# Other places and another order for the weights that land early in a two-layer trunk

**Profile.** The page is one execution under the profiler, slowest core; times in us unless marked ns, Lnnn a source line. Parts: engine busy times, 40 slices in busy tenths (PEclk is TensorE's granted clock), DMA queues, the critical chain, the costliest instruction groups (busy, mean ns, idle before and its releaser), DMA issues.

```text
span 808.2 us, 18204 instructions
## 1 busy us (share of the span) xinstructions
PE 776.5 (96%) x7765; PEld 571.9 (71%) x7765; DVE 372.8 (46%) x722; ACT 293.4 (36%) x584; POOL 71.2 (9%) x96
## 2 busy tenths in 40 slices
PE   8999899999999999999998999999999999999895
PEld 7965779999999999997587986545455545433331
DVE  5788878666666564568787672101010101010110
ACT  7477646555445353445955322110110101010100
POOL 3650020000000000000002310001001000100002
PEclk9999999999999999999998999999999999999998
DMA  9705234555568856251342579999999999999994
GB/s 322 237 2 168 56 106 152 161 180 172 168 188 225 223 144 188 67 165 52 135 159 83 221 306 425 424 424 399 418 419 411 412 411 425 400 426 410 424 423 133
DMA packets 88139, 207.42 MB, mean 257 GB/s; under 512 B 6016, under 2 KB 72320, under 8 KB 75776
## 3 DMA queue, kind: packets, MB, share of 16 engines
q1 hardware_dynamic: 85488, 201.80, 66.9%
q0 software_dynamic: 2000, 3.67, 2.4%
q10 hardware_dynamic: 576, 0.87, 0.4%
HBM read 202.66 MB, written 3.67 MB: 255 GB/s over the span
## 4 chain that ended last, share of the span: by engine, by line
PE 72%; DMA 15%; DVE 8%; SPq 2%; issue 2%; ACT 1%; POOL 0%; ACTq 0%; DVEq 0%; POOLq 0%
PE ps L2682 16%; PE ps L743 12%; PE ps L745 11%; PE ps L744 11%; DMA extra<-in_expert_gate_dram 9%; PE ps L2698 6%; DMA late<-in_expert_down_dram 5%; PE ps L2283 2%; DVE wlo L1526 2%; SPq L872 2%; PE ps L2343 1%; DMA raw<-in_w_in_dram 1%; PE ps L2404 1%; PE ps L2730 1%; PE ps L2302 1%
## 5 line engine op out<-in xcount | busy, mean ns | idle before, releaser
L743 PE MATMUL ps<-uhi,whi 128*128 128x272 f32 (+2 forms) x576 | 168.7, 293 | 0.5 <-DVE wlo L1526 0.5
L745 PE MATMUL ps<-uhi,wlo 128*128 128x272 f32 (+2 forms) x576 | 165.6, 287 | 0.0
L744 PE MATMUL ps<-ulo,whi 128*128 128x272 f32 (+2 forms) x576 | 165.1, 287 | 0.0
L1526 DVE TENSOR_TENSOR wlo<-raw,whi 128x1024 fp32r<-128x1024 f32 (+2 forms) x106 | 132.3, 1265 | 45.6 <-ACT whi L1078 44.0
L1078 ACT ACTIVATE whi<-raw 128x1024 fp32r<-128x1024 f32 (+2 forms) x106 | 112.2, 1079 | 58.7 <-PE ps L745 53.5
L743 PEld LDWEIGHTS ps<-uhi,whi 128*128 128x128 f32 (+1 forms) x576 | 107.8, 187 | 4.1 <-issue 2.2
L744 PEld LDWEIGHTS ps<-ulo,whi 128*128 128x128 f32 (+1 forms) x576 | 108.1, 188 | 0.5
L745 PEld LDWEIGHTS ps<-uhi,wlo 128*128 128x128 f32 (+1 forms) x576 | 107.9, 187 | 0.0
L2682 PE MATMUL ps<-extra,xs 128*32 128x352 f32 x1120 | 85.3, 459 | 2.2 <-DMA extra<-in_expert_gate_dram 1.9
L2071 DVE SCALAR_TENSOR_TENSOR hact<-sg,slotg,ps 128x352 f32<-128x352 f32 x20 | 10.5, 577 | 157.6 <-PE ps L2682 157.6
L2682 PEld LDWEIGHTS ps<-extra,xs 128*32 128x32 f32 x1120 | 42.1, 110 | 43.9 <-issue 8.8
(11 more groups left out here) (349 smaller groups left out, 1195.1 us busy)
## 6 DMA issues: line engine op xcount, KB each, us to landing
raw<-in_expert_up_dram SPq DMA_DIRECT2D x15, 1408.0 KB, 25.7
extra<-in_expert_up_dram SPq DMA_DIRECT2D x14, 1408.0 KB
extra<-in_expert_gate_dram SPq DMA_DIRECT2D x14, 1408.0 KB, 21.4
late<-in_expert_gate_dram SPq DMA_DIRECT2D x14, 1408.0 KB
raw<-in_expert_down_dram SPq DMA_DIRECT2D x8, 1536.0 KB, 27.0
raw<-in_ffn_w_gate_dram SPq DMA_DIRECT2D x11, 1024.0 KB, 5.3
raw<-in_ffn_w_up_dram SPq DMA_DIRECT2D x11, 1024.0 KB, 5.3
raw<-in_ffn_w_down_dram SPq DMA_DIRECT2D x8, 1408.0 KB, 7.0
```

The costliest lines, as they stand in the source:

```text
L743: pe.matmul(dst, wh, xh, start=start, stop=False, skip_group_check=True)
L744: pe.matmul(dst, wh, xl, start=False, stop=False, skip_group_check=True)
L745: return pe.matmul(dst, wl, xh, start=False, stop=stop, skip_group_check=True)
L1526: dve.tensor_tensor(placed(wlo, s, src), src, placed(whi, s, src).bitcast(F32), ALU.subtract).then_inc(lo_done, 1)
```

**Old kernel.**

| what | before |
|---|---|
| median of 3 runs | 809.53 us |
| profiled execution, span | 808.2 us |
| TensorE matmuls busy | 776.5 us (96%) |
| VectorE, ScalarE busy | 372.8 us, 293.4 us |
| DMA engines busy in the last 16 of 40 slices | 9 tenths or more, but for the last (4) |
| HBM read | 202.66 MB |
| chain that ended last | PE 72%, DMA 15%, DVE 8% |

**Computes.**

```python
for l in range(DEPTH):
    u = rmsnorm(h, norm_mix_g[l])
    cq, ckv, kr, xr, gt = jnp.split(u @ w_in[l], SPLITS, axis=-1)
    att = mla_mixer(cq, ckv, kr, ...)
    rnn = rglru_mixer(xr, gt, ...)
    mix = jnp.concatenate([rmsnorm(att, ...), rmsnorm(rnn, ...)], axis=-1)
    h = h + mix @ w_out[l]
    u = rmsnorm(h, norm_ffn_g[l])
    if l % 2 == 0:
        h = h + (silu(u @ w_g) * (u @ w_u)) @ w_d
    else:   # gates: softmax of the two largest router logits, 0 elsewhere
        for e in range(8):
            y = silu(u @ w_g[e]) * (u @ w_u[e])
            h = h + (gates[:, e:e+1] * y) @ w_d[e]
return h[:, N_META:]
```

**Modification.**

`raw` slots become narrower (2,304 instead of 3,072 elements), and the two rings become one with pieces of 1,024 instead of 1,536. So the first input weights land as two loads, and each column block of the dense down weights as three loads and three splits instead of one and two. The room goes to expert places: fourteen, with three spares that are filled during the second layer's mixer, three places in `raw`, three in the ring's room, two in `late`, one at the end, and two passing places that are used once. The first expert's down chunks are loaded ahead of the second expert's gate chunks. The tokens of the first expert have a tensor of their own (`xs0`), as the passing place lies elsewhere. The arithmetic is the same.

```diff
 RAW = 4
+LAND = 2304
 SLOT = 3072
 SPL = 4
-PIECE = 1536
+PIECE = 1024
 GC = 256
 QUART = FE // 4
 TOK = 32
 CAPS = (3, 2, 3, 2, 3, 2, 3, 2)
 ORDER_OF = (0, 1, 5, 2, 6, 3, 7, 4)
-EXTRA = 4
-SPARE, LATE, END, TEMP = RAW + EXTRA, RAW + EXTRA + 1, RAW + EXTRA + 3, RAW + EXTRA + 4
-PLACES = TEMP + 1
+SPARES, IN_RAW, IN_RING = 3, 3, 3
+RAW_PLACE, RING_PLACE = SPARES, SPARES + IN_RAW
+LATE = RING_PLACE + IN_RING
+END, TEMP, TEMP2 = LATE + 2, LATE + 3, LATE + 4
+PLACES = TEMP2 + 1
...
-PER_MIX = 12
+PER_MIX = 13
...
+DN_ROWS = [(0, 8), (8, 15), (15, FC)]
+N_UP = 2 * (FF // GC)
+N_DN = len(DN_ROWS) * KD
+MIX0 = [0, PER_MIX + N_UP + N_DN]
+SPLIT0 = [0, MIX_SPLIT + 2 * N_UP + N_DN]
...
-PLACE = [SPARE, 0, 1, 2, 3, 4, 5, TEMP, 6, 7, LATE, LATE + 1, END]
-FIRST = len(PLACE)
-HELD = [None] * FIRST
-for _n in range(N_PASS):
-    if len(PLACE) < N_PASS and PLACE[_n] != TEMP:
-        HELD.append(_n)
-        PLACE.append(PLACE[_n])
-TURN = [PLACE[:_n].count(PLACE[_n]) + 1 for _n in range(N_PASS)]
+LOADS = [*range(8), *range(12, 16), *range(8, 12), *range(16, N_PASS)]
+OPENING = {0: 0, 1: 1, 2: 2, 3: TEMP, 4: TEMP2, 5: RAW_PLACE, 6: RAW_PLACE + 1, 7: RING_PLACE + 2, 8: RAW_PLACE + 2,
+           9: RING_PLACE + 1, 10: RING_PLACE, 11: LATE, 12: LATE + 1, 15: END}
+PLACE, TURN, HELD, _use = [None] * N_PASS, [0] * N_PASS, [None] * N_PASS, 0
+for _at, _n in enumerate(LOADS):
+    if _at in OPENING:
+        PLACE[_n] = OPENING[_at]
+    else:
+        while PLACE[_use] in (TEMP, TEMP2):
+            _use += 1
+        PLACE[_n], HELD[_n] = PLACE[_use], _use
+        _use += 1
+    TURN[_n] = PLACE.count(PLACE[_n])
...
-        raw = sb("raw", [P, RAW, SLOT])
-        ring = ExitStack()
-        whi = sb("whi", [P, SPL, PIECE], F32R, to=ring)
-        wlo = sb("wlo", [P, SPL, PIECE], F32R, to=ring)
-        ring.close()
-        extra = sb("extra", [P, EXTRA, SLOT])
-        spare_slot = sb("spare_slot", [P, SLOT])
+        raw = sb("raw", [P, RAW, LAND])
+        other = ExitStack()
+        ring = sb("ring", [P, SPL, 2, PIECE], F32R, to=other)
+        other.close()
+        extra = sb("extra", [P, IN_RING, SLOT])
+        spare_slot = sb("spare_slot", [P, SPARES, SLOT])
...
+        temp = sb("temp", [P, 2 * FE], to=other)
...
+        temp2 = sb("temp2", [P, SLOT], to=first)
...
         def expert_slot(s):
 
-            if s < RAW:
-                return raw[:, (MOE0 + s) % RAW, :]
-            if s < SPARE:
-                return extra[:, (1, 3, 0, 2)[s - RAW], :]
-            return {SPARE: spare_slot[:, :], LATE: late[:, 0, :], LATE + 1: late[:, 1, :], END: end[:, :], TEMP: temp[:, :]}[s]
-
-        def tile_of(i, g):
-
-            at = TOK * (TILES0[i] + g)
-            return slice(at, at + TOK)
+            if s < SPARES:
+                return spare_slot[:, s, :]
+            if s < RING_PLACE:
+                at = SLOT * (s - RAW_PLACE)
+                return raw[:, :, :].rearrange("p a n -> p (a n)")[:, at:at + SLOT]
+            if s < LATE:
+                return extra[:, s - RING_PLACE, :]
+            return {LATE: late[:, 0, :], LATE + 1: late[:, 1, :], END: end[:, :], TEMP: temp[:, :], TEMP2: temp2[:, :]}[s]
...
+            early = list(range(SPARES))
+
             def first_chunk():
 
-                to, src = expert_chunk(SPARE, "gate", 0, 0)
-                sp.dma_start(to, src).then_inc(expert_in[SPARE], 16)
+                n = early.pop(0)
+                to, src = expert_chunk(PLACE[n], "gate", n, 0)
+                sp.dma_start(to, src).then_inc(expert_in[PLACE[n]], 16)
...
-                    if l and j == WO:
+                    if l and j in (WO - 1, WO, PER_MIX - 1):
                         first_chunk()
...
+            for u in range(N_DN):
+                n = FF0 + N_UP + u
+                m, part = divmod(u, 3)
+                k0, k1 = DN_ROWS[part]
+                freed(n, need_lo=FFS0 + (2 * (N_UP + u - RAW + 1) if u < RAW else 2 * N_UP + u - RAW + 1))
+                sp.dma_start(slot_of(n, k1 - k0, P), dsrc[:, k0:k1, m * P:(m + 1) * P]).then_inc(landed[n % RAW], 16)
...
-            for n in range(1, N_PASS):
+            for n in LOADS[SPARES:]:
                 what, i = WEIGHTS[n // 4]
-                if n <= RAW:
-                    freed(n, need_lo=MOES0 + 2 * (n - RAW))
-                elif n < FIRST:
-                    if PLACE[n] in (RAW, RAW + 1):
-                        freed(n, need_filled=B[1, "wo", 5].ready())
-                    elif PLACE[n] < LATE or PLACE[n] == TEMP:
-                        freed(n, need_filled=B[1, "wo", KD - 1].ready())
-                    elif PLACE[n] == LATE:
-                        freed(n, need_filled=B["ht", 1, 1].ready())
-                    elif PLACE[n] == END:
-                        sp.wait_ge(out_done, 16)
-                else:
+                if HELD[n] is not None:
                     sp.wait_ge(chunk_used, HELD[n] + 1)
+                elif PLACE[n] == TEMP:
+                    sp.wait_ge(filled, B[1, "rnvar"].ready())
+                elif PLACE[n] == TEMP2:
+                    sp.wait_ge(filled, B[1, "o", 2].ready())
+                elif PLACE[n] < RING_PLACE:
+                    sp.wait_ge(lo_done, MOES0 - 4 + 2 * (PLACE[n] - RAW_PLACE))
+                elif PLACE[n] < LATE:
+                    sp.wait_ge(filled, B[1, "wo", (7, 6, 4)[PLACE[n] - RING_PLACE]].ready())
+                elif PLACE[n] == LATE:
+                    sp.wait_ge(filled, B["ht", 1, 1].ready())
+                elif PLACE[n] == END:
+                    sp.wait_ge(out_done, 16)
...
+                        k0, k1 = DN_ROWS[part]
+                        if part == 0:
+                            pe.wait_ge(emptied[b.bank], b.emptied(m // 4))
+                        q = dense_block(b, FFS0 + 44 + 3 * m + part, range(k0, k1), P, 0, dense_in, row0=k0,
+                                        start=part == 0, stop=part == 2)
+                        q.then_inc(filled if part == 2 else down_used, 1)
+
+                    pe.wait_ge(alo_done, 5)
+                    down(0, 0)
+                    pe.wait_ge(alo_done, 9)
+                    down(0, 1)
+                    down(1, 0)
                     pe.wait_ge(alo_done, 12)
-                    for m in range(KD):
-                        i, q = divmod(m, 4)
-                        if m >= 2:
-                            b = B["dn", q]
-                            pe.wait_ge(emptied[b.bank], b.emptied(i))
+                    down(0, 2)
+                    for m in range(1, KD):
+                        if m > 1:
                             down(m, 0)
-                        down(m, 1).then_inc(filled, 1)
+                        down(m, 1)
+                        down(m, 2)
```

More of the change, by code:

```diff
@@ L219 @@
 W_IN_COLS = [(0, QL), (QL, KVL + ROPE), (XR0, GC), (XR0 + GC, GC), (XR0 + DH2, GC), (XR0 + DH2 + GC, GC)]
-CHUNK_OF_IN = [0, 1, 2, 3, 6, 7]
-UQ, UKV, WO = 4, 5, 8
+CHUNK_OF_IN = [0, 2, 3, 4, 7, 8]
+UQ, UKV, WO = 5, 6, 9
 W_IN_PIECES = [(0, m * P, P) for m in range(QC)] + [(1, 0, P), (1, P, P), (1, KVL + ROPE - QKH, QKH)]
@@ L512, in build @@
         onehot = sb("onehot", [P, 2, SLOTS], F32R, to=moe)
-        xs = sb("xs", [P, KD, SLOTS], to=moe)
+        other = ExitStack()
+        below_temp = sb("below_temp", [P, 1376], to=other)
+        temp = sb("temp", [P, 2 * FE], to=other)
+        other.close()
+        xs = sb("xs", [P, KD, 2 * HALF], to=moe)
+        xs0 = sb("xs0", [P, KD, TOK * CAPS[0]], to=moe)
         sg = sb("sg", [P, 3, QUART], to=moe)
@@ L516, in build @@
         first = ExitStack()
-        temp = sb("temp", [P, SLOT], to=first)
+        temp2 = sb("temp2", [P, SLOT], to=first)
         first.close()
@@ L539, in build @@
         x_in = [sem(f"x{n}_in") for n in range(PARTS)]
-        first_in = [sem(f"first{n}_in") for n in range(PARTS - 1)]
+        first_in = [sem(f"first{n}_in") for n in range(PARTS // 2)]
+        down_used = sem("down_used")
         part_used = sem("part_used")
@@ L667, in piece_used @@
                 return FFB + c + 1
-            return B["dn", 0].order + (c - 44) // 2 + 1
+            return B["dn", 0].order + (c - 44) // 3 + 1
         def later(k):
@@ L680, in mix_piece @@
             if j < PARTS:
-                return MIX0[l], piece_of(MIX0[l], KD, QL, 0, QL)[:, 2 * j:2 * j + 2, :]
+                land, at = MIX0[l] + j // 2, j % 2 * 2
+                return land, piece_of(land, KD // 2, QL, 0, QL)[:, at:at + 2, :]
             if j < N_IN:
@@ L689, in ff_piece, with tokens_of @@
         def ff_piece(c):
-            n, m = divmod(c, 2)
             if c < 44:
+                n, m = divmod(c, 2)
                 return FF0 + n, piece_of(FF0 + n, KD, GC, m * P, P)
-            return FF0 + n, piece_of(FF0 + n, FC, P, 0, P)[:, m * FC // 2:(m + 1) * FC // 2, :]
+            n = FF0 + N_UP + c - 44
+            k0, k1 = DN_ROWS[(c - 44) % 3]
+            return n, piece_of(n, k1 - k0, P, 0, P)
         def expert_slot(s):
```

(126 more changed lines are left out.)

10 lines of the change are left out of this document (3 added, 7 removed).

**Effect.** Change in run time: +0.30%.

The changed kernel takes 811.77 us (median of 20 runs, 809.14 to 813.62); the kernel before took 809.87 us in the same comparison (20 runs, 807.83 to 812.65). The ratio is 1.0030, with a 95% interval of 1.0021 to 1.0038; the two medians alone give 1.0023. The profiled execution has a span of 809.0 us against 808.2.

What follows compares the result with a forecast made beforehand. The prediction took the landing of the last expert weights plus a fixed tail to bound the kernel. It summed 809.5 us + 2 (lag) - 1 (smaller down pieces) = 810.5 us, range 804.0 to 814.0.

Steps and rivals of the forecast that it cites:

- What bounds it: Expert stage: the end is the landing of the last expert weights plus a fixed tail.
- The size of the lead: Expert weight loads: eleven or twelve chunks landed by 478 us instead of eight; three are worth 10 us.
- Its loss: First expert: the DMA stands for some 8 us from about 502 us, so the 10 us lead is lost at once.
- The reason given for it: Twelve places circulate as before; the eighteenth load now waits for the first up's second chunk, ending at 510.3 us.
- The lag of 2 us: Eighteenth chunk lands near 516.3 us instead of near 514.5; this lag of 2 us stays to the end.
- The 1 us: Smaller down pieces, where TensorE is full: should give or cost under 1 us; entered as minus 1 us.
- the sum: Whole kernel: 809.5 + 2 - 1 = 810.5 us.
- within 0.3% of the kernel before: Whole kernel's time: chance 0.45, against 0.25 for faster and 0.30 for slower by over 0.3%.

Runs made afterwards that it cites:

- the shorter gather: 32 of the gather's 64 matmuls (tokens' low parts) left out: kernel before 808.76 us (0.9981 of the whole one), changed kernel 809.11 us (0.9979 of the kernel before).
- the second occasion: The changed kernel timed and traced once more, nothing altered: 810.56 us, 1.0011 of the kernel before.
- two variants of the changed kernel: Changed kernel with the eighteenth load waiting one chunk more (811.27 us), and with the second passing place holding the first up's last chunk (810.90 us).

**Why the prediction was right in the main mechanism and off in some of its terms.**

The main cause is this: the two new passing places and the early loads put the DMA 5.18 MB ahead when TensorE starts the first expert's gate (125.75 MB left to move instead of 130.93, 12.4 us at 418 GB/s, a rate of the full slices), and all of it is lost within 46 us, because the queue then has nothing that it may issue. There are still only twelve places that are filled again, so after 491.44 us the next load waits for a place until 509.27 us, the DMA engines fall to 56, 4 and 124 GB/s from 500 to 512 us, and 46 us after the first gate 112.10 MB are left, against 111.82 before. In these 12 us alone 0.74 MB are moved instead of 5.08, which is 10.4 us of the 13.1 lost. With the early loads taken away by one wait, and all else as changed, the DMA has no such gap and the kernel takes 809.51 us, where the kernel before took 810.77 on the same occasion (0.9994 of it, 0.9977 to 1.0011): the lead buys nothing. That the changed kernel then ends 1.5 us later in its trace than the kernel before, from the first gate on, is another matter: 1.3 us of it arise in the last seven chunks, and their cause is not shown.

Point by point:

- What bounds it. That the end of this kernel is the landing of the last expert weights, and TensorE counts only where it sets when loads are issued, held in the traces. With 2.8 us of TensorE taken out between the first gate and the first up, the time from the first gate to the last chunk fell by 3.2 us in the changed kernel and by 0.1 us in the kernel before. The times are less clear: so shortened, the kernel before took 808.76 us instead of 810.77 (0.9981, 0.9965 to 0.9997), and its trace does not tell where most of that comes from.
- The size of the lead, put at eleven or twelve chunks instead of eight and 10 us, was right in the main: 3.6 chunks, or 12.4 us, by the bytes.
- Its loss, put at a stand of some 8 us from 502 us until the second chunk of the first up ends near 510.3, was right: nearly nothing was moved from 501 to 510 us, and the load went out at 509.27.
- The reason given for it was half worked out. I named the twelve places that circulate, as before, but timed the loss by the eighteenth load alone, which waits for the second chunk of the first up. With the second passing place holding a later chunk, that load went out 3.5 us sooner after the first gate, but only 1.9 us were won, as the DMA stood again (313 and 210 GB/s) until the twenty-first load, which went out 41.2 us after the gate in both. So the limit is the count of places that are filled again, not only which chunk the passing ones hold; no run had a thirteenth such place, which would be the direct test.
- The lag of 2 us, said to arise with the gap and to stay, was wrong in where it arises. The bytes left to move show 0.28 MB, or 0.7 us, 46 us after the first gate, when the DMA is full again. TensorE comes to the down of the last two experts 294.02 us after the first gate, 0.2 us later than before (293.79). The other 1.3 us arise in the last seven chunks, which take 25.11 us to the last one instead of 23.84, as TensorE waits 0.89 and 0.77 us for the last two chunks instead of 0.29 and 0.27. Together 1.5 us, near the 2 us of the forecast, but by another way, so the agreement is luck. The bytes don't explain these 1.3 us: when TensorE comes to that down, the load queue has 8.30 MB left instead of 8.18, which is 0.3 us. The kernel without the lead needs 23.87 us there. With the gap made 3.6 us longer the last chunks were quick again (23.87 us), so the gap alone does not say how the last ones land, and why they land late in both traces of the changed kernel stays open.
- The 1 us that the sum takes off for the smaller down pieces, which were said to give or cost under 1 us, had no reason for its sign, and no gain was seen. From 200 to 300 us TensorE is busy for 100.00 of 100 us in both kernels, and the first gate of the changed kernel and its variants starts between 478.23 and 481.14 us, against 479.46 and 478.71 in the two traces of the kernel before, whole and with the shorter gather. Without that term the sum would have been 811.5 us; measured were 811.77, but as the 2 us in it came by another way, that closeness is no proof.
- The outcome lies on a border. The forecast was 810.5 us, within 0.3% of the kernel before as the likeliest, and the measured ratio is 1.0030. The size of the measured loss is itself loose: 1.0030 (1.0021 to 1.0038) at first, 1.0011 (0.9995 to 1.0027) on the second occasion. The kernel without the early loads was not timed on the same occasion as the changed one.

On an empty queue the first passing chunk of 1,408 KB took 6.1 us from issue to landing, with the next load following 1.42 us behind it, where a full queue delivers one in about 3.45 us (1,408 KB at 418 GB/s). The Trainium skill, "DMA: Bandwidth & Descriptors", section "Anatomy of one DMA — SWDGE (gpsimd) path", puts a fixed 2.0 us beside bytes at 436 GB/s, for transfers on GpSimd's path; an estimate by that page is 5.3 us for such a chunk. The trace, of a load issued by SyncE, has 6.1 us, and that decides here.

**What to carry to other kernels.**

In this kernel loading ahead paid only as far as places came free: so count the places that are filled again, not all places, and ask when the consumer frees the first one after the opening. A place that is used once gives one early chunk and takes one turn out of the rotation, so a stage that is full of transfers anyway can give the lead back as a gap later, as here. To see it, compare what the DMA still has to move at the start of the stage and some way into it, before looking at the end.

**What the runs showed of the hardware that I had not expected.**

The start of the first expert's gate moved by 2.9 us among the eight traces (478.23 to 481.14), more than the effect under study. Part of this is TensorE's clock. The kernel before, windows of the time around the last attention products (length, busy us of PE, PEld, DVE, ACT and POOL, granted clock, DMA share, GB/s):

```profile
438.00:439.80 1.80, 1.80 (x4) 0.77 (x4) 0.74 (x2) 0.00 (x0) 1.53 (x2) 0.50 0.98 419
439.80:441.00 1.20, 1.20 (x9) 1.20 (x8) 1.02 (x3) 0.33 (x1) 0.00 (x0) 0.57 0.36 150
```

The changed kernel:

```profile
438.00:439.80 1.80, 1.80 (x12) 1.32 (x11) 1.72 (x3) 0.00 (x0) 1.77 (x1) 1.00 0.68 144
439.80:441.00 1.20, 1.20 (x13) 1.20 (x12) 0.97 (x3) 0.72 (x2) 0.41 (x2) 1.00 0.84 357
```

A granted clock of 0.50 is the lower level, 1.2 GHz. In the kernel before TensorE is on it from 438.0 to 439.8 us, after a stretch (435 to 438 us) with 2.38 us of 3 busy, and the 0.57 of the next row says that it stays there for most of the time to 441.0 us; from 441 to 443 us the clock is 1.00 again. In this trace of the changed kernel it stays at 2.4 GHz, after a stretch just as busy. Over this part the kernel before goes from 0.43 us ahead (436.69 against 437.12 us, at the same step of the attention) to 1.18 us behind (443.17 against 441.99), which is nearly all of the first gate's 1.23 us between the two traces. It goes with neither kernel: the changed kernel's second trace has a granted clock of 0.54 from 438 to 441 us and takes 1.67 us for two attention products, and the kernel before with the shorter gather takes 0.91 us for them. Nor is it the whole spread: two variants of the changed kernel that also take 0.91 us start the gate at 480.32 and 481.14 us, as they come to them 2 to 3 us later, and why they do is not shown.

The last transfers do not end together. DMA traffic of the changed kernel, 776 to 806 us in 40 slices of 0.75 us:

```profile
GB/s 421 388 415 442 410 421 448 442 388 442 410 410 475 404 360 442 377 333 300 251 268 289 280 232 223 119 92 60 11 0 0 22 0 11 0 19 87 123 126 14
```

From 788 us on the rate falls over some 8 us, though the last load was issued from 759.22 us on and all that is left has long been queued; the last chunk is used at 797.36 us. The load queue's packets, MB and share of the 16 DMA engines' time from 790 to 791 us, and both queues from 792 to 797 us:

```profile
q1 hardware_dynamic: 25, 0.26, 60.9%
...
q0 software_dynamic: 262, 0.35, 43.8%
q1 hardware_dynamic: 79, 0.54, 26.0%
```

At 790 us the loads fill only 61% of the engines' time, and no other queue takes the rest. From 791 us on GpSimd's writes of output rows (q0) are moved as well, and they take more of the engines' time than the last loads. The kernel before shows the same (47.1% and 36.0% from 792 to 797 us). Whether these writes hold up the last weights, no run tested, and no row here splits the traffic by engine, so which engine was last stays open.
